# Mixer RMS norms by token-major sums, small roots and spreading products, and separate PSUM banks for the two GLA head pairs

## The diff under test

The squares become the left operand of products with one column of the constant matrix, so that the sums over the channels land with a token to a partition: eight columns of 128 tokens for each norm, six norms, in two stages (the first pair's heads, S5 and RG-LRU; then the second pair's heads). VectorE adds EPS, GpSimd raises the 32 or 16 columns to the power -0.5, and TensorE spreads each column back over the partitions, with the column broadcast as left operand and the identity as right operand. The Ln, Exp and Newton passes are gone; VectorE multiplies by the spread roots from PSUM. The pairs' outputs have banks of their own, 4 to 7 and 0 to 3, and ScalarE copies each output to SBUF beside squaring it. The order of the parts, of the first output weight tile's split and of the table load is changed as shown.

```diff
-        SCORE_BANK, TURN_BANK, KV_BANK, OUT_BANK, SUM_BANK = ((0, 2), (2, 0)), (4, 0), ((4, 6), (0, 2)), (4, 6), (0, 2)
+        SCORE_BANK, TURN_BANK, KV_BANK, OUT_BANK = ((0, 2), (2, 0)), (4, 0), ((4, 6), (0, 2)), ((4, 6), (0, 2))
...
             pe.wait_ge(*gla_dve.by(t, "masked", 1))
             pe.wait_ge(*gla_dve.by(t, "state", N_CHUNK - 2))
-            for b in OUT_BANK:
+            for b in OUT_BANK[t]:
                 claim_wide(b)
             for m in range(NT):
                 c0 = (m % 4) * P
-                for hh, b in enumerate(OUT_BANK):
+                for hh, b in enumerate(OUT_BANK[t]):
                     head = 2 * t + hh
                     mm(ps[:, b + m // 4, c0:c0 + P], v_tok[:, m, head * GLA_DV:(head + 1) * GLA_DV],
                        gla_sm[t][:, hh, m * P:(m + 1) * P], True, False)
                 for c in range(2):
-                    for hh, b in enumerate(OUT_BANK):
+                    for hh, b in enumerate(OUT_BANK[t]):
                         n, r64 = 2 * m + c, slice(64 * hh, 64 * hh + 64)
                         last = mm(ps[:, b + m // 4, c0 + c * GLA_C:c0 + (c + 1) * GLA_C], state_of(t, n)[r64, :],
                                   qb[t][r64, n * GLA_C:(n + 1) * GLA_C], False, c == 1)
             last.then_inc(*gla_pe.done(t, "out"))
-            for hh, b in enumerate(OUT_BANK):
-                free_wide(b, gla_dve.by(t, "normed", hh))
-
-        def pe_gla_sum(t, hh):
-            bank = SUM_BANK[hh]
+            for hh, b in enumerate(OUT_BANK[t]):
+                free_wide(b, gla_act.by(t, "copy", hh))
+
+
+
+        MIX_NORMS = ("gla00", "gla01", "s5", "rg", "gla10", "gla11")
+
+        def mix_columns(name):
+            n = MIX_NORMS.index(name)
+            return slice(n * NT, (n + 1) * NT)
+
+        def pe_mix_sums(stage, bank, norms):
+
+            claim(bank)
+            for n, (name, tiles) in enumerate(norms):
+                mean = mean_kv if len(tiles) == 1 else mean_q
+                for of, ready in tiles:
+                    pe.wait_ge(*ready)
+                for m in range(NT):
+                    for k, (of, ready) in enumerate(tiles):
+                        last = mm(ps[:, bank, n * NT + m:n * NT + m + 1], of[:, m * P:(m + 1) * P], mean[:, 0:1], k == 0,
+                                  k == len(tiles) - 1)
+            last.then_inc(*mix_pe.done("sum", stage))
+            bank_free[bank] = mix_small.by(stage)
+
+        def dve_mix_small(stage, bank, norms):
+            dve.wait_ge(*mix_pe.by("sum", stage))
+            at = mix_columns(norms[0])
+            ts(mix_ms[:, at.start:at.start + len(norms) * NT], ps[:, bank, 0:len(norms) * NT], EPS, ALU.add).then_inc(
+                *mix_small.done(stage))
+
+        def pool_mix_roots(stage, norms):
+            pool.wait_ge(*mix_small.by(stage))
+            at = mix_columns(norms[0])
+            of = mix_ms[:, at.start:at.start + len(norms) * NT]
+            pool.e.tensor_tensor(of, of, minus_half[:, 0:1].to_broadcast([P, of.shape[-1]]), ALU.pow).then_inc(
+                *mix_root.done(stage))
+
+        def pe_mix_spread(stage, name, bank, used):
             claim_wide(bank)
-            pe.wait_ge(*gla_act.by(t, "sq", hh))
-            mm_wide(bank, full, mean_kv[:, :], norm_sq[t][hh][:, :]).then_inc(*gla_pe.done(t, "sum", hh))
-            free_wide(bank, gla_dve.by(t, "norm", hh, "n1"))
+            pe.wait_ge(*mix_root.by(stage))
+            at = mix_columns(name).start
+            for m in range(NT):
+                last = mm(wide(bank)[:, m * P:(m + 1) * P], mix_ms[:, at + m:at + m + 1].to_broadcast([P, P]), ident[:, :])
+            last.then_inc(*mix_pe.done("spread", name))
+            free_wide(bank, used)
+
+        MIX_FIRST, MIX_LAST = ("gla00", "gla01", "s5", "rg"), ("gla10", "gla11")
+        SPREAD_BANK = {"gla00": 4, "gla01": 6, "s5": 4, "rg": 6, "gla10": 2, "gla11": 4}
+
+        def gla_squares(t, hh):
+            return f"gla{t}{hh}", ((norm_sq[t][hh][:, :], gla_act.by(t, "sq", hh)),)
 
 
         norm_sq = [[kl[0], kl_tok[0]], [qk_rows[1], ix_places[0]]]
-        norm_r = [[ke[0], qe[0]], [qk_rows[3], ix_places[1]]]
+        norm_o = [[ke[0], qe[0]], [qk_rows[3], ix_places[1]]]
...
-            fn(norm_sq[t][hh][:, :], wide(OUT_BANK[hh]), ACT.Square).then_inc(*gla_act.done(t, "sq", hh))
-
-        def act_gla_root(t, hh):
-            act.wait_ge(*gla_pe.by(t, "sum", hh))
-            rsqrt(norm_r[t][hh][:, :], wide(SUM_BANK[hh]), gla_act, t, "norm", hh).then_inc(*gla_act.done(t, "root", hh))
+            fn(norm_sq[t][hh][:, :], wide(OUT_BANK[t][hh]), ACT.Square).then_inc(*gla_act.done(t, "sq", hh))
+            fn(norm_o[t][hh][:, :], wide(OUT_BANK[t][hh]), ACT.Copy).then_inc(*gla_act.done(t, "copy", hh))
 
...
         def dve_gla_out(t):
             for hh in range(2):
-                head, root, o = 2 * t + hh, norm_r[t][hh][:, :], norm_sq[t][hh][:, :]
-                dve.wait_ge(*gla_act.by(t, "root", hh))
-                newton(root, o, wide(SUM_BANK[hh]), gla_dve, t, "norm", hh).then_inc(*gla_dve.done(t, "r", hh))
-                dve.wait_ge(*gla_dve.by(t, "r", hh))
-                stt(o, wide(OUT_BANK[hh]), v2("gla_norm", neg2), root, ALU.mult, ALU.mult).then_inc(
-                    *gla_dve.done(t, "normed", hh))
+                name, head, o = f"gla{t}{hh}", 2 * t + hh, norm_o[t][hh][:, :]
+                dve.wait_ge(*mix_pe.by("spread", name))
+                dve.wait_ge(*gla_act.by(t, "copy", hh))
+                stt(o, o, v2("gla_norm"), wide(SPREAD_BANK[name]), ALU.mult, ALU.mult).then_inc(*gla_dve.done(t, "normed", hh))
                 dve.wait_ge(*gla_dve.by(t, "normed", hh))
                 tt(y[:, head, :], y[:, head, :], o, ALU.mult).then_inc(*gla_dve.done(t, "y", hh))
 
...
         def dve_rg_norm():
-            dve.wait_ge(*rg_act.by("root"))
-            newton(u[:, 1, :], ra[:, 0, :], wide(RG_BANK), rg_dve, "norm").then_inc(*rg_dve.done("r"))
-            dve.wait_ge(*rg_dve.by("r"))
+            dve.wait_ge(*mix_pe.by("spread", "rg"))
             for t in range(2):
-                stt(yr[t][:, :], yr[t][:, :], v2("rg_norm", neg2)[:, t:t + 1], u[:, 1, :], ALU.mult,
+                stt(yr[t][:, :], yr[t][:, :], v2("rg_norm")[:, t:t + 1], wide(SPREAD_BANK["rg"]), ALU.mult,
                     ALU.mult).then_inc(*rg_dve.done("out", t))
 
...
-        def pe_rg_sum():
-            claim_wide(RG_BANK)
-            for t in range(2):
-                pe.wait_ge(*rg_act.by("sq", t))
-                last = mm_wide(RG_BANK, full, mean_q[:, :], ra[:, t, :], t == 0, t == 1)
-            last.then_inc(*rg_pe.done("sum"))
-            free_wide(RG_BANK, rg_dve.by("norm", "n1"))
-
-        RG_BANK, S5_BANK, GLU_BANK = 2, 0, (0, 2)
...
-        OUT2_K = (4, 5, 0, 1, 6, 7, 2, 3)
+        OUT2_K = (0, 1, 4, 5, 6, 7, 2, 3)
...
         def act_mixed(ks):
             for k in ks:
-                if k == OUT2_K[0]:
-                    act.wait_ge(*rg_dve.by("y", 1))
-                    act_tile(out2_tile(0))
...
             pe_gla_kv(1)
             pe_gla_out(0)
-            pe_gla_sum(0, 0)
-            pe_gla_sum(0, 1)
             pe_gla_out(1)
-            pe_s5_sum()
-            pe_rg_sum()
-            pe_gla_sum(1, 0)
-            pe_gla_sum(1, 1)
+            two = lambda tiles, of: tuple((tile[:, :], of.by("sq", k)) for k, tile in enumerate(tiles))
+            pe_mix_sums(0, 4, (gla_squares(0, 0), gla_squares(0, 1), ("s5", two(xc, s5_act)),
+                               ("rg", two((ra[:, 0, :], ra[:, 1, :]), rg_act))))
+            for hh in range(2):
+                pe_mix_spread(0, f"gla0{hh}", SPREAD_BANK[f"gla0{hh}"], gla_dve.by(0, "normed", hh))
+            pe_mix_sums(1, 2, (gla_squares(1, 0), gla_squares(1, 1)))
+            pe_mix_spread(0, "s5", SPREAD_BANK["s5"], s5_dve.by("out", 1))
+            pe_mix_spread(0, "rg", SPREAD_BANK["rg"], rg_dve.by("out", 1))
+            for hh in range(2):
+                pe_mix_spread(1, f"gla1{hh}", SPREAD_BANK[f"gla1{hh}"], gla_dve.by(1, "normed", hh))
+
+        def pool_mixers():
+            pool_mix_roots(0, MIX_FIRST)
+            pool_mix_roots(1, MIX_LAST)
 
         def act_mixers():
             act_rg_gates(0)
@@ -2401,20 +2415,14 @@
             act_rg_inputs()
             act_s5_squares()
             act_rg_roots()
-            act.e.preload_act_table_set("natural_log_exp_and_others")
             act_gla_square(0, 0)
             act_gla_square(0, 1)
-            act_gla_root(0, 0)
-            act_gla_root(0, 1)
-            act_s5_norm()
             act_rg_squares()
-            act_rg_norm()
-            act_mixed(OUT2_K[:3])
+            act.wait_ge(*rg_dve.by("y", 1))
+            act_tile(out2_tile(0))
             act_gla_square(1, 0)
             act_gla_square(1, 1)
-            act_gla_root(1, 0)
-            act_gla_root(1, 1)
-            act_mixed(OUT2_K[3:6])
```

(40 more changed lines are left out.)

## The computation

```python
def rmsnorm(x, g):
    xf = x.astype(jnp.float32)
    y = xf * lax.rsqrt(jnp.mean(xf * xf, axis=-1, keepdims=True) + EPS)
    return y.astype(x.dtype) * g
...
    o = (o_intra + o_inter).transpose(0, 2, 3, 1, 4).reshape(B, L, H, DV)    # H 4, DV 128
    o = rmsnorm(o, norm_g).reshape(B, L, H * DV).astype(q.dtype)
    return o * jax.nn.silu(g)
...
        y_gla = gla_mixer(q, k, v, g, gk_low, gla_w_gk_up[l], gla_b_gk[l], gla_norm[l])
        y_s5 = rmsnorm(s5_mixer(...), s5_norm[l])      # 256 channels
        y_rg = rmsnorm(rglru_mixer(...), rg_norm[l])   # 256 channels
        x = x + jnp.concatenate([y_gla, y_s5, y_rg], axis=-1) @ w_out[l]
```

## The kernel as it stood

| | |
|---|---|
| time, median of 3 (us) | 3241.93 (3240.23 to 3244.14) |
| the profiled execution's own time (us) | 3238.94 |
| its span in the trace (us) | 3237.1 |
| mean granted TensorE clock | 0.955 |
| busy: PE, DVE, ACT, POOL | 93%, 56%, 35%, 12% |
| chain that ended last, by engine | PE 76%, DVE 11%, ACT 8%, issue 2%, DMA 2%, POOL 1% |

### Its profile

The page is one execution under the profiler, slowest core; times in us unless marked ns, Lnnn a source line. Parts: engine busy times, 40 slices in busy tenths (PEclk is TensorE's granted clock), DMA queues, the critical chain, the costliest instruction groups (busy, mean ns, idle before and its releaser), DMA issues.

```text
span 3237.1 us, 39991 instructions
## 1 busy us (share of the span) xinstructions
PE 3015.0 (93%) x16616; PEld 2488.9 (77%) x16616; DVE 1804.5 (56%) x2621; ACT 1140.5 (35%) x2005; POOL 388.5 (12%) x330
## 2 busy tenths in 40 slices
PE   5999999899998999998899997999779999999996
PEld 3998877777876988877787775776547888887885
DVE  7124367767765133577767645999464444443344
ACT  2222466764322212557653323133232111111232
POOL 0042023421000060024420000000000000000000
PEclk7999999999999999998999998999689999999998
DMA  6111100000242111100000121110022111112112
GB/s 232 41 48 54 52 30 1 1 1 14 92 149 94 46 52 36 55 21 1 1 14 1 66 96 39 33 48 22 1 97 92 46 46 52 47 51 80 49 47 74
DMA packets 50854, 163.92 MB, mean 51 GB/s; under 512 B 8417, under 2 KB 12017, under 8 KB 48625
## 3 DMA queue, kind: packets, MB, share of 16 engines
q1 hardware_dynamic: 50672, 161.36, 14.8%
HBM read 144.56 MB, written 16.78 MB: 50 GB/s over the span
## 4 chain that ended last, share of the span: by engine, by line
PE 76%; DVE 11%; ACT 8%; issue 2%; DMA 2%; POOL 1%; SPq 0%; DVEq 0%; ACTq 0%; POOLq 0%
PE ps L366 71%; PE ps L381 5%; ACT e L384 3%; DVE at_nm L975 3%; ACT pt L384 1%; DVE acc_mod L393 1%; DMA wa<-ada 1%; ACT stk L384 0%; DVE na_s L968 0%; DVE pt L1065 0%; DVE stk L393 0%; ACT na_k L384 0%; DVE na_q L393 0%; DVE na_kl L393 0%; DMA w_raw<-w_out 0%
## 5 line engine op out<-in xcount | busy, mean ns | idle before, releaser
L384 ACT ACTIVATE w_hi<-w_raw 128x1024 fp32r<-128x1024 f32 (+3 forms) x155 | 150.7, 973 | 1014.3 <-PE ps L366 989.1
L387 DVE TENSOR_TENSOR w_lo<-w_raw,w_hi 128x1024 fp32r<-128x1024 f32 (+3 forms) x155 | 176.3, 1138 | 424.9 <-ACT w_hi L384 424.8
L366 PE MATMUL ps<-h_hi,w_hi 128*128 128x512 f32 x1040 | 328.4, 397 | 33.1 <-DVE h_lo L393 10.3
L366 PE MATMUL ps<-w_hi,h_hi 128*128 128x512 f32 (+3 forms) x1024 | 356.5, 348 | 2.5 <-ACT lat_sq L384 1.7
L384 ACT ACTIVATE e<-ps,at_nm 128x1024 f32<-128x1024 f32 x224 | 249.7, 1115 | 301.3 <-DVE at_nm L975 283.1
L366 PE MATMUL ps<-w_lo,h_hi 128*128 128x512 f32 (+3 forms) x1024 | 353.8, 346 | 0.0
L366 PE MATMUL ps<-w_hi,h_lo 128*128 128x512 f32 (+3 forms) x1024 | 353.6, 345 | 0.0
L975 DVE TENSOR_REDUCE at_nm<-ps 128x1 f32<-128x1024 f32 x224 | 268.4, 1216 | 106.3 <-PE ps L366 105.0
L366 PE MATMUL ps<-h_lo,w_hi 128*128 128x512 f32 x1040 | 322.9, 392 | 0.0
L366 PE MATMUL ps<-h_hi,w_lo 128*128 128x512 f32 x1040 | 322.3, 391 | 0.0
L366 PE MATMUL ps<-stk,stk 96*128 96x512 f32 x832 | 260.2, 432 | 24.8 <-ACT stk L384 14.2
(11 more groups left out here) (362 smaller groups left out, 5169.0 us busy)
## 6 DMA issues: line engine op xcount, KB each, us to landing
wa<-ada SPq DMA_DIRECT2D x16, 1536.0 KB, 7.3
w_raw<-w_up SPq DMA_DIRECT2D x44, 512.0 KB, 3.6
w_raw<-w_out SPq DMA_DIRECT2D x24, 512.0 KB, 4.3
x_all<-x SPq DMA_DIRECT2D x24, 512.0 KB, 2.9
wd<-w_down SPq DMA_DIRECT2D x44, 256.0 KB, 2.6
na_bias<-na_bias SPq DMA_DIRECT2D x12, 768.0 KB, 4.2
x<-xT SPq DMA_DIRECT2D x16, 512.0 KB, 8.3
w_raw<-w_g SPq DMA_DIRECT2D x16, 512.0 KB, 3.5
```

The lines of the kernel that those rows point to most:

```text
L366: return pe.e.matmul(out, lhsT, rhs, start=start, stop=stop)
L384: return act.e.activation(out, in_, func, **kw)
L387: return dve.e.tensor_tensor(out, a, b, op)
```

## Timing with the edit

Change in run time: -0.27%.

The changed kernel takes 3231.82 us (median of 20, 3226.35 to 3242.27), the kernel before, run as often, 3242.14 us: ratio 0.9973, 95% interval 0.9964 to 0.9982. By this ratio it is 0.27% faster, about 9 us (the two medians lie 10.3 us apart); the prediction was 2.6 us slower than the time it started from. The profiled execution has a span of 3235.9 us against 3237.1; in it the mixers begin 9.3 us later than in that of before, so the two traces are compared from one event on: the first output product of GLA's first pair (2285.6 before, 2294.9 after). Intervals from this common event are rounded to a tenth.

What follows compares the result with a forecast made beforehand. It took the stretch as latency-bound, gated by the seventh part's split: start 18.2 us earlier, way to the gate 21 us longer (64.3 to 85.5), gate plus 3 us, the rest unchanged, so 3244.5 us, range 3230 to 3251.

Steps and rivals of the forecast that it cites:

- The gate: VectorE's split of the seventh part releases the residual loads, behind which the third weight tile waits; predicted to move plus 3 us.
- The earlier start: GLA's second pair's output products, with banks of their own, follow the first pair's at once, starting 18.2 us earlier.
- the first sums: On TensorE after the second pair's products: 96 one-column instructions at half clock, 0.21 us each, 20 us.
- the root: GpSimd's power of 32 columns after the first sums, predicted to take 5.5 us.
- The step that failed: TensorE after the root: six spreads at 0.29 us an instruction, 28 us, and 32 instructions of second sums, 7 us.
- A second step: VectorE after TensorE's end: last head normalised in 2.5 us, fifth to seventh parts split at 1.22 us each.
- the sum of the prediction: From the second pair's products to the gate: 64.3 us becomes 85.5, 21 more, with the start 18.2 us earlier.
- the first term: The six spreads and second sums on TensorE, predicted at 28 us and 7 us.
- The case for the other side: TensorE's clock goes to full during sums and spreads: some 22 us less, time about 3224 us; faster given 0.24.

## Afterwards

### Why the prediction was wrong

It forecast 3244.5 us and a small loss; measured were 3231.82 us, a ratio of 0.9973 (0.9964 to 0.9982). The time lies in the stated range of 3230 to 3251, which was wide enough to hold a gain; the direction was wrong.

**What the measured gain comes from.** In the kernel before, 100.3 us pass from the first output product of GLA's first pair to the loads of the residual, which hold back the third output weight tile; in the changed kernel 90.7, and all that comes after the third tile's start is unchanged (829.3 and 829.6 us). The main cause is the new order together with banks of its own for each pair: the second pair's products start 18.3 us earlier, and their squares follow after 0.1 us instead of 22.5. With this order and these banks, but the wide norms put back, the interval was 88.0 us and the ratio 0.9961 (0.9950 to 0.9973): VectorE, which in the kernel before had stood still for 25.3 us waiting for S5's root, worked through without a stop. The small roots are not needed for the gain and on top of it cost 2.8 us at that point: they shorten VectorE's work from 45.3 to 25.3 us, but let it begin 22.9 us later (65.5 against 42.6), behind 20.7 us of one-column sums and 5.4 us of GpSimd's root. With the small roots kept and the shared banks and TensorE's old order put back, the interval was 91.4 us and the ratio 0.9978 (0.9967 to 0.9989); 7.8 of those 8.9 us are the second pair's products, which ran there at full clock, in 9.8 us instead of 17.6. That kernel kept the new order of ScalarE and of the parts, so what the small roots win without any of the new order is not shown. The two parts of the change overlap and don't add.

**The gate was right.** The prediction said that the split of the seventh part, which releases the residual loads, sets the third tile's start, and that the rest is slack. In the kernel before, the changed one and four variants the loads' start and the third tile's start moved together: 20.6 to 21.9 us lay between the two wherever the gate stood.

**The earlier start, the first sums and the root were right.** The prediction had the second pair's products ending 35 us after the common event (the first output product of the first pair), sums of 20 us and a root of 5.5, so that the first spread would come 61.7 us after it. Measured: products to 35.2 us, sums of 20.7, a root of 5.43, the first spread at 61.7. The 0.21 us an instruction of the sums held as well (0.215 measured), though its stated row, 11 instructions in 2 us, would give 0.18: a window also counts the instructions that it cuts at its ends.

**The step that failed** is the term of the six spreads and the second sums: 28 + 7 = 35 us of TensorE, taken at half clock. It took 16.4 us. Two things were wrong in it. The clock was taken as 0.50 throughout, from two stretches in which TensorE was busy at 0.50; it went to 1.00 4.4 us after the first spread and stayed. And the rate, 0.29 us an instruction, was read from the output products; a spread instruction at 0.50 takes 0.21 to 0.22 us (19 in 4.00 us). At half clock but the true rate the term is 96 x 0.22 + 32 x 0.215 = 28 us, so the rate accounts for 7 us of the error and the clock for nearly 12.

**A second step was off, the other way.** The prediction let VectorE's last work, one head and three splits, follow TensorE's end by about 6.2 us. Measured were 12.6 us, because VectorE was by then the engine that held up the gate: from its first pass on S5's spread its norms and splits take 17.7 us with hardly a gap. So the sum of the prediction, 61.7 + 35 + 6.2 = about 103 us, became 61.7 + 16.4 + 12.6 = 90.7.

**That the first term turned the sign is shown.** With every spread and every second sum issued twice TensorE needed 33.9 us for them, nearly the 35 predicted. The interval was 102.9 us and the time 1.0014 of before (1.0001 to 1.0027), where the prediction had 1.0008. That the interval meets the predicted sum so closely is partly luck: there, too, the gate stood 17.7 us behind VectorE's first pass on S5's spread, and not where a tail of 6.2 us behind TensorE would put it.

**The case for the other side was named and weighted too low.** The prediction gave 0.24 to a gain, and as the strongest way to it the clock going to full during sums and spreads, with 22 us less and 3224 us. (By its own terms half of 20 + 7 + 28 us would be 27.5.) The clock went to full in the spreads and second sums only: the first sums stayed at 0.50 for their whole 20.7 us. The kernel before held the warning (PEclk is the third figure from the end):

```profile
2304.00:2306.00 2.00, 1.48 (x2) 0.84 (x3) 0.00 (x0) 1.29 (x2) 0.00 (x0) 0.50 0.00 0
2306.00:2308.00 2.00, 2.00 (x4) 0.78 (x3) 0.00 (x0) 0.10 (x1) 0.00 (x0) 0.67 0.00 0
2308.00:2310.00 2.00, 1.58 (x4) 0.38 (x2) 0.00 (x0) 1.97 (x2) 0.00 (x0) 1.00 0.00 0
...
2342.00:2344.00 2.00, 2.00 (x4) 0.88 (x3) 0.00 (x0) 0.00 (x0) 0.00 (x0) 0.50 0.00 0
2344.00:2346.00 2.00, 1.67 (x3) 0.34 (x1) 0.00 (x0) 0.29 (x1) 0.00 (x0) 0.78 0.00 0
```

The wide sums follow the first pair's output products at 2304.5, and within 4 us the clock goes from 0.50 to 1.00. The wide sums of S5 follow the second pair's at 2339.15, and it rises again some 6 us later. The prediction read a clock of 0.52 over one window of 24 us as that of the output products; they ran at 0.50, and what lay above it was this second rise, in the sums at the window's end. The level in one kind of product was no evidence for the next.

The Trainium skill, "TensorE: Matmul & The Clock Gate", section "Part 1: The HAM clock gate", says that "the default state is throttled, and activity releases the throttle". The trace agrees for the spreads. It differs for what ran before them: through output products and one-column sums TensorE was busy for 56 us, from 2294.9 to 2350.7, and the granted clock stayed at 0.50. Here the measurement decides.

**What stays open:** what it is in the spreads that the clock rose on. The stop ahead of them is not it: with that stop filled by more one-column products, 0.76 us idle instead of 5.88, the clock came back as early. That it is the kind of product fits the traces, but no run varied only that. Open as well is how the gain of the new order divides between the banks, ScalarE's earlier squares and the order of the parts, since no run changed only one of them.

### What to carry to other kernels

When a stage of small products is priced, read its rate and its clock from products of the same shape, and give the case in which the clock is the other one a chance of its own, since here that one term turned the sign. Two changes that both shorten one chain should be priced apart as well as together: the order with its own banks gave the whole gain without the small roots (88.0 us against 90.7), and would have done. A serial detour (sums, a root on a slow engine, spreads) that halves an engine's work gains nothing if that engine starts as much later as it gets shorter.

### What the runs showed of the hardware

The same output products of one pair took 17.6 us at a granted clock of 0.50 and 9.8 us at 1.00, with TensorE busy throughout in both; they ran at the level at which they began, 0.50 in the kernel before and 1.00 behind the spreads, in which it had risen. One-column float32 products with a 128x128 left operand took about 0.215 us an instruction at 0.50 (32 in 6.96 us) and 0.11 at 1.00 (16 in 1.84). They did not always keep theirs: behind the spreads the 32 of the changed kernel ran at 1.00, but with the second sums doubled, 64 instructions in a row, the clock fell to 0.50 while they ran. GpSimd's power took 5.43 us for 32 columns and 2.90 for 16, so 0.16 us a column, as between 8 and 96 columns in the kernel before (1.64 and 15.6 us).
